# Mean square of the first RMS norm: from rows before the transpose to columns after it

**Profiler page.** How to read it: one execution, slowest core, us unless ns; L and a number is a source line. 1 busy time by engine, 2 the same in 40 slices (tenths; PEclk the granted TensorE clock), 3 DMA queues, 4 the chain that set the end, 5 groups by cost and what they waited for, 6 DMA issues and landing times.

```text
span 2090.6 us, 34145 instructions
## 1 busy us (share of the span) xinstructions
PE 1973.5 (94%) x11697; PEld 1871.8 (90%) x11697; DVE 1571.2 (75%) x2247; ACT 1072.6 (51%) x2053; POOL 408.8 (20%) x370
## 2 busy tenths in 40 slices
PE   7789899999998899999999889999999899999997
PEld 6788787787886699999999889999999799999997
DVE  6757767668688788788887857777777767777776
ACT  5565554644645555555555535444445544444443
POOL 3526646456485101000000001000000100000000
PEclk9889999999999999999999999999999999999999
DMA  6677676776865697757877866657757845555554
GB/s 186 198 195 246 195 230 213 222 250 191 250 197 173 186 331 252 232 189 249 264 231 250 290 196 203 187 168 230 235 182 241 264 149 175 176 176 178 177 176 127
DMA packets 368591, 442.17 MB, mean 212 GB/s; under 512 B 24640, under 2 KB 298592, under 8 KB 368448
## 3 DMA queue, kind: packets, MB, share of 16 engines
q1 hardware_dynamic: 366560, 434.64, 67.1%
q0 software_dynamic: 1888, 5.67, 0.8%
HBM read 346.00 MB, written 94.32 MB: 211 GB/s over the span
## 4 chain that ended last, share of the span: by engine, by line
PE 68%; DVE 13%; issue 7%; POOL 5%; ACT 4%; DMA 2%; SPq 0%; DVEq 0%; POOLq 0%; ACTq 0%
PE results L2106 20%; PE tail L2106 14%; PE scores_a L2106 13%; PE results L1887 10%; PE aux L2106 8%; DVE w_lo L1392 2%; DVE hn_lo L1539 1%; DVE xc L1451 1%; PE aux L2010 1%; POOL prob L942 1%; DMA out<-hid_y 1%; ACT w_hi L980 1%; DVE w_lo L1549 1%; POOL xrow L913 1%; DVE av L1582 1%
## 5 line engine op out<-in xcount | busy, mean ns | idle before, releaser
L1062 ACT ACTIVATE w_hi<-w_raw 128x512 fp32r<-128x512 f32 (+1 forms) x424 | 299.2, 729 | 342.1 <-PE results L2106 151.5
L1549 DVE TENSOR_TENSOR w_lo<-w_raw,w_hi 128x512 fp32r<-128x512 f32 (+1 forms) x424 | 342.3, 825 | 24.2 <-ACT w_hi L1062 23.8
L1887 PE MATMUL results<-xg_hi,w_hi 128*128 128x448 f32 (+1 forms) x560 | 212.2, 379 | 26.6 <-DVE w_lo L1392 21.0
L1887 PE MATMUL results<-xg_hi,w_lo 128*128 128x448 f32 (+1 forms) x560 | 201.8, 360 | 0.0
L1887 PE MATMUL results<-xg_lo,w_hi 128*128 128x448 f32 (+1 forms) x560 | 201.7, 360 | 0.0
L980 ACT ACTIVATE w_hi<-raw 128x1024 fp32r<-128x1024 f32 x110 | 116.5, 1059 | 163.8 <-PE results L1887 162.8
L2106 PE MATMUL results<-hn_hi,w_hi 128*128 128x348 f32 x576 | 187.3, 325 | 7.1 <-ACT held L1297 1.9
L1392 DVE TENSOR_TENSOR w_lo<-raw,w_hi 128x1024 fp32r<-128x1024 f32 x110 | 155.8, 1416 | 50.5 <-ACT w_hi L980 50.4
L2106 PE MATMUL results<-hn_lo,w_hi 128*128 128x348 f32 x576 | 185.3, 322 | 0.0
L2106 PE MATMUL results<-hn_hi,w_lo 128*128 128x348 f32 x576 | 185.3, 322 | 0.0
L2106 PE MATMUL scores_a<-hn_hi,w_hi 128*128 128x348 f32 x480 | 156.2, 325 | 0.7 <-DVE hn_lo L1539 0.4
(11 more groups left out here) (281 smaller groups left out, 5623.8 us busy)
## 6 DMA issues: line engine op xcount, KB each, us to landing
w_raw<-s_raw SPq DMA_DIRECT2D x120, 512.0 KB, 4.0
w_raw<-in_w_up SPq DMA_DIRECT2D x144, 256.0 KB, 3.9
w_raw<-in_w_down SPq DMA_DIRECT2D x144, 256.0 KB, 3.6
w_lo<-s_scratch SPq DMA_DIRECT2D x72, 512.0 KB, 4.2
w_hi<-s_scratch SPq DMA_DIRECT2D x144, 256.0 KB, 3.4
raw<-in_w_in SPq DMA_DIRECT2D x70, 512.0 KB, 5.1
s_raw<-xrow SPq DMA_DIRECT2D x46, 512.0 KB, 5.6
s_scratch<-w_lo SPq DMA_DIRECT2D x36, 512.0 KB, 5.4
```

The source lines that it names most:

```text
L1062: nc.scalar.activation(ring(w2_hi, u, ks[0], len(ks)), raw_slots(u, ks[0], len(ks)), ACT.Copy)\
L1549: nc.vector.tensor_tensor(w2_lo[u.s][:, PHYS[ks[0]]:PHYS[ks[0]] + len(ks), :], raw_slots(u, ks[0], len(ks)), ring(w2_hi.bitcast(F32), u, k ...
L1887: last = nc.tensor.matmul(out, wt, x(kx), start=(start and i == 0 and part == 0), stop=(stop and i == len(ks) - 1 and part == 2))
```

**Starting point.**

| what | value |
|---|---|
| median of 3 runs | 2090.36 us (2089.64 to 2092.69) |
| the profiled execution: its time, its span | 2092.69 us, 2090.6 us |
| TensorE matmul busy | 1973.5 us (94%) |
| VectorE busy | 1571.2 us (75%) |
| ScalarE busy | 1072.6 us (51%) |
| GpSimd busy | 408.8 us (20%) |
| chain that ended last, by engine | PE 68%, DVE 13%, issue 7%, POOL 5%, ACT 4% |

**Task.**

```python
def rmsnorm(x, g):
    xf = x.astype(jnp.float32)
    y = xf * lax.rsqrt(jnp.mean(xf * xf, axis=-1, keepdims=True) + EPS) * g.astype(jnp.float32)
    return y.astype(x.dtype)

def block(x, ...):
    xn = rmsnorm(x, norm_mix_g)
    z = xn @ w_in                      # q | k | v | u | gate, 1792 columns
    ...
    h = x + jnp.concatenate([attn_out, lru_out], axis=-1) @ w_out
    hn = rmsnorm(h, norm_ffn_g)
    y = h + jnp.square(jax.nn.relu(hn @ w_up)) @ w_down
```

**Modification.** Before, ScalarE squares x in rows (112 tokens on partitions, 1024 features along the free axis) and accumulates each row's sum. It takes the square root of these few sums, VectorE their reciprocal, ScalarE puts them on a diagonal, and TensorE multiplies ones by the diagonal, which leaves the factor of every token on all partitions; `deviation1` copies it. After, ScalarE squares the eight tiles of `xT` one by one, GpSimd adds them into `sumsq`, and one product of ones by `sumsq` gives the sums of all partitions; `deviation1` takes the square root of 128 x 448, and VectorE the reciprocal in place, ahead of the first `take_z`. The squares are interleaved with the high parts of x. (Declarations and semaphores left out.)

```diff
@@ GpSimd @@
+            def add_square(blk, c):
+                sums = blk.before(7)
+                pool.wait_ge(x_sq, blk.before(8) + c + 1)
+                if c == 1:
+                    nc.gpsimd.tensor_tensor(sumsq[:, 0:blk.n], sq[:, 0, 0:blk.n], sq[:, 1, 0:blk.n], ALU.add)\
+                      .then_inc(sum_done, 1)
+                else:
+                    pool.wait_ge(sum_done, sums + c - 1)
+                    nc.gpsimd.tensor_tensor(sumsq[:, 0:blk.n], sumsq[:, 0:blk.n], sq[:, c % 2, 0:blk.n], ALU.add)\
+                      .then_inc(sum_done, 1)
+            def sum_squares(blk):
+                for c in range(1, KT):
+                    add_square(blk, c)
...
@@ end of GpSimd's mix_block @@
+                if not blk.last:
+                    sum_squares(blk.next())
+
+            sum_squares(Block1(0))
             mix_block(Block1(0))
...
@@ ScalarE @@
-                nc.scalar.activation(rt[0:blk.xr, 0:D], x_rows(blk, r), ACT.Square, accum_out=rowstat[0:blk.xr, 0, r:r + 1])\
-                  .then_inc(row_sq, 1)
...
-                nc.scalar.activation(rowstat[m, 1, 0:blk.tiles], rowstat[m, 0, 0:blk.tiles], ACT.Sqrt, scale=1.0 / D,
-                                     bias=eps_t[m, 0:1]).then_inc(row_std, 1)
...
-                for r in rs:
-                    nc.scalar.activation(diag[m, r * blk.xr:(r + 1) * blk.xr], ident[m, 0:blk.xr], ACT.Copy,
-                                         scale=rowstat[m, 2, r:r + 1]).then_inc(diag_done, 1)
+            def square_x(blk, cs):
+                for c in cs:
+                    if c == 0:
+                        act.wait_ge(xt_copied, blk.before(8, 6) + 2 * blk.tiles)
+                    if c >= 2:
+                        act.wait_ge(sum_done, blk.before(7) + max(1, c - 2))
+                    nc.scalar.activation(sq[:, c % 2, 0:blk.n], xT[:, c, 0:blk.n], ACT.Square).then_inc(x_sq, 1)
...
@@ deviation1 @@
-                nc.scalar.activation(rstd[:, 0:blk.n], aux[:, 0, 0:blk.n], ACT.Copy).then_inc(std_done, 1)
+                nc.scalar.activation(rstd[:, 0:blk.n], aux[:, 0, 0:blk.n], ACT.Sqrt, scale=1.0 / D, bias=eps_t[:, 0:1])\
+                  .then_inc(std_done, 1)
...
@@ end of ScalarE's mix_block @@
                     copy_x(nxt, 0)
-                    square_row(nxt, 0)
                     step1(blk, Z1 + 3)
                     copy_x(nxt, 1)
-                    square_row(nxt, 1)
                     copy_x(nxt, 2)
-                    square_row(nxt, 2)
                     step1(blk, 18)
                     copy_x(nxt, 3)
-                    high_x(nxt, (0, 1))
-                    square_row(nxt, 3)
-                    row_deviation(nxt)
-                    step1(blk, 19)
-                    high_x(nxt, (2, 3, 4))
-                    step1(blk, 20)
-                    high_x(nxt, (5, 6, 7))
-                    row_diagonal(nxt, range(4))
+
+                    for unit, work in ((19, "s0 s1 h0 s2 h1 s3"), (20, "s4 h2 s5 h3 s6 h4"), (21, "s7 h5 h6 h7")):
+                        for item in work.split():
+                            (square_x if item[0] == "s" else high_x)(nxt, (int(item[1]),))
+                        if unit < 21:
+                            step1(blk, unit)
                     step1(blk, 21)
...
@@ ScalarE, first block @@
-            high_x(first, range(4))
-            split1(first, 1)
-            square_row(first, 1)
-            high_x(first, (4, 5))
-            square_row(first, 2)
-            high_x(first, (6, 7))
-            row_deviation(first)
-            row_diagonal(first, range(3))
+            for c in range(KT):
+                square_x(first, (c,))
+                high_x(first, (c,))
+                if c == 3:
+                    split1(first, 1)
...
@@ VectorE @@
-                nc.vector.reciprocal(rowstat[m, 2, 0:blk.tiles], rowstat[m, 1, 0:blk.tiles]).then_inc(row_inv, 1)
...
                 dve.wait_ge(std_done, blk.before(1) + 1)
+                link(nc.vector.reciprocal(rstd[:, 0:n], rstd[:, 0:n]))
                 for u in range(Z1):
                     take_z(blk, u)
...
@@ TensorE, sum_all1 @@
-                pe.wait_ge(diag_done, blk.before(4, 3) + blk.tiles)
+                pe.wait_ge(sum_done, blk.before(7) + 7)
                 if blk.first:
                     pe.wait_ge(const_set, 4)
-                for r in range(blk.tiles):
-                    at = slice(r * blk.xr, (r + 1) * blk.xr)
-                    last = nc.tensor.matmul(aux[:, 0, at], ones[0:blk.xr, :], diag[0:blk.xr, at], start=True, stop=True)
-                last.then_inc(sum_all, 1)
+                nc.tensor.matmul(aux[:, 0, 0:blk.n], ones[:, :], sumsq[:, 0:blk.n], start=True, stop=True).then_inc(sum_all, 1)
```

More of the change, by code:

```diff
@@ L87 @@
 K_SAMPLE = CHUNK + FIRST
-CHAIN1 = 40
+CHAIN1 = 41
 V_GMIX, V_GFFN, V_CW, V_CB, V_BA, V_BX, V_LAM, V_SC, V_SL = 0, 8, 16, 32, 36, 40, 44, 48, 60
@@ L293, in build_program @@
         sq = sb1("sq", [P, 2, B1])
-        diag = sb1("diag", [P, B1])
-        rowstat = sb1("rowstat", [P, 3, 4])
+        sumsq = sb1("sumsq", [P, B1])
         rstd = sb1("rstd", [P, B1])
@@ L378, in build_program @@
         x_in = [sem(f"x_in{r}") for r in range(4)]
-        xt_ready, xt_copied = sem("xt_ready"), sem("xt_copied")
-        row_sq, row_std, row_inv, diag_done = sem("row_sq"), sem("row_std"), sem("row_inv"), sem("diag_done")
+        xt_ready, xt_copied, x_sq, sum_done = sem("xt_ready"), sem("xt_copied"), sem("x_sq"), sem("sum_done")
         xg_hi_done, xg_lo_done = sem("xg_hi_done"), sem("xg_lo_done")
@@ L886, in _ @@
             nc.gpsimd.memset(ones[:, :], 1.0).then_inc(const_set, 1)
+            def add_square(blk, c):
[8 more added lines that the diff above has]
+                      .then_inc(sum_done, 1)
             def square_sums():
+                pool.wait_ge(sum_done, Block1(NB1).before(7) + 7)
                 pool.wait_ge(sums_out[2], 16 * Block1(NB1, last=True).sum_steps(2))
@@ L1002, in high_x @@
                                          scale=vec[:, V_GMIX + c:V_GMIX + c + 1]).then_inc(xg_hi_done, 1)
[L1004 to L1011, removed]
-                nc.scalar.activation(rt[0:blk.xr, 0:D], x_rows(blk, r), ACT.Square, accum_out=rowstat[0:blk.xr, 0, r:r + 1])\
-                  .then_inc(row_sq, 1)
-            def row_deviation(blk):
-                m = slice(0, blk.xr)
-                act.wait_ge(row_sq, blk.before(4, 3) + blk.tiles)
-                nc.scalar.activation(rowstat[m, 1, 0:blk.tiles], rowstat[m, 0, 0:blk.tiles], ACT.Sqrt, scale=1.0 / D,
-                                     bias=eps_t[m, 0:1]).then_inc(row_std, 1)
-            def row_diagonal(blk, rs):
-                m = slice(0, blk.xr)
-                act.wait_ge(row_inv, blk.before(1) + 1)
-                for r in rs:
-                    nc.scalar.activation(diag[m, r * blk.xr:(r + 1) * blk.xr], ident[m, 0:blk.xr], ACT.Copy,
-                                         scale=rowstat[m, 2, r:r + 1]).then_inc(diag_done, 1)
+            def square_x(blk, cs):
[5 more added lines that the diff above has]
+                    nc.scalar.activation(sq[:, c % 2, 0:blk.n], xT[:, c, 0:blk.n], ACT.Square).then_inc(x_sq, 1)
             def deviation2(b):
@@ L1219, in _ @@
             copy_x(first, 0)
-            square_row(first, 0)
             copy_x(first, 1)
@@ L1436, in take_z @@
                         ins.then_inc(freed, 1)
-            def row_inverse(blk):
-                m = slice(0, blk.xr)
-                dve.wait_ge(row_std, blk.before(1) + 1)
-                nc.vector.reciprocal(rowstat[m, 2, 0:blk.tiles], rowstat[m, 1, 0:blk.tiles]).then_inc(row_inv, 1)
             def convolve(blk, j):
@@ L1656, in mix_block @@
                             input_low(0, couple - 1)
-                    if nxt and couple == 2:
-                        row_inverse(nxt)
                     if nxt and couple >= 1:
@@ L1691, in _ @@
             low_x(first, range(4, KT))
-            row_inverse(first)
             dve.wait_ge(const_in, 5 * 16)
```

**Forecast.** Bound taken: the chain of waits through VectorE at phase one's start and four block boundaries. Terms 4.5 + 0.5 + 2.8 + 1 = 8.8 us slower, about 1 us absorbed, gave 2098 us, range 2091 to 2106.

**Effect.** Slower: a run takes 1.1% more time than it did.

The changed kernel took 2113.42 us (median of 4 runs, 2111.16 to 2114.36) against 2091.23 us for the kernel before: ratio 1.0108, 95% interval 1.0095 to 1.0120, some 22 us slower. Measured once more, beside the last two experiments and on their chip, it was 2110.53 us against 2091.48 us, ratio 1.0094 (1.0077 to 1.0111), 19.1 us slower. A single execution varies by several us (2111.16 to 2118.17 us over all ten of the changed kernel), so differences of 2 or 3 us between kernels stand on medians and not on one trace.

A forecast was written before the change was run, and what follows sets the result against it.

The forecast's parts named there:

- The reciprocal: VectorE, block start: 2.98 us, less idle 0.96 and 0.56, stalls TensorE's gates 1.5 us per middle block, 0.5 in the last.
- The adds: GpSimd's adds slow VectorE's low parts and splits at block ends: 0.7 us allowed at each of four boundaries, 2.8 us.
- The adds' own time: GpSimd, phase one: 1.24 us per add of 448 columns, 8.7 us for seven, done just before the sum is wanted.
- ScalarE: Phase one: freed time pays nothing, as it idled there; the boundary square root and table load hide behind low parts.
- the first block: Start of phase one: square sums are finished late and in series, costing 1 us.
- Absorption: Later waits on transfers and GpSimd were to absorb about 1 us of the 8.8 us summed.

The follow-up runs named there:

- the last two experiments: Changed kernel without the reciprocal and with one add of seven: 2092.51 us; kernel before with an unread reciprocal and seven unread adds: 2106.91 us.

**Why the prediction had the direction and missed the size.**

The forecast was 2098 us, 8 us slower, range 2091 to 2106; the change cost 22 us (2113.42 against 2091.23 us; 19 us when it was repeated). The main cause: two additions hold VectorE up at the block boundaries of phase one, a 2.94 us reciprocal at the start of the block and GpSimd's seven adds at the end of the one before, and TensorE waits for VectorE at both places. Put into the kernel before with nothing else changed, the reciprocal alone cost 5.9 us, the adds alone 7.0 us, and both together 15.4 us. With both taken out of the changed kernel (no reciprocal, one add of seven) it was 1.0 us above the kernel before.

**The reciprocal: right.** The prediction scaled 2.32 us for 348 columns to 2.98 us for 448, took off the two gaps of VectorE behind it (0.96 and 0.56 us), and charged 1.5 us in each middle block and 0.5 us in the last, 5.0 us in all. The instruction took 2.94 us and alone it cost 5.9 us (interval of the ratio 1.0013 to 1.0038, so 2.7 to 7.9 us). The stall is where it was put: the gate products of the three middle blocks wait for the convolution 1.59, 1.83 and 2.38 us where they had waited 0, 0.60 and 0.23 us, 1.7 us more in the mean, and those of the last block don't wait for it.

**The adds: right mechanism, far too small.** This is the step that failed. The prediction saw that VectorE's low parts run slower beside a busy GpSimd, and allowed 0.7 us per boundary, 2.8 us. The adds alone cost 7.0 us. A pair of low parts that lay clear of GpSimd (1.27 us) came to lie under the adds (3.05 us), 1.5 us each and not the 1.1 us that the same instruction had taken beside GpSimd's other work; the weight split ahead of the pair took 1.64 us in place of 1.23 us. By these two the next instruction of VectorE, `hacc`, which frees a bank that TensorE needs, came 2.2 us late, and 1.79 us of it reached TensorE as a wait. With the adds alone `hacc` came 1.9 us late and TensorE waited 1.41 us. So the slack was 0.45 us in both. The allowance of 0.7 us was not worked out from anything: the trace of before had the low parts at 0.62 and 1.11 us, and the path from them to `hacc` and TensorE was not followed.

**The adds' own time: too small.** Scaled from 1.92 us for 696 columns they were to take 1.24 us, 8.7 us in a series. The first took 1.16 us, the six behind it 1.53 us in the mean, and with ScalarE's squares between them the series ran from 424.70 to 436.29 us, 11.6 us. So it ran into the next three low parts as well, which began at 435.21 us (2.76 us where they had taken 1.85 us). It did end before TensorE wanted the sum, as forecast.

**ScalarE: right for the most part.** It gave nothing back and, by the median, cost next to nothing; the kernel with ScalarE's new order, one add and no reciprocal had a ratio of 1.0006 (0.9996 to 1.0015). The square root with its 1.28 us table load was ready before VectorE wanted it at the four boundaries. In the first block it was not: VectorE stood 3.14 us for it, where before it had stood 1.55 us for the copy.

```profile
27.86 1.95 DVE L1542 RECIPROCAL rstd<-rstd 128x288 f32<-128x288 f32 x1 [3.14 <-ACT rstd L1092]
```

The prediction gave the first block 1 us. Up to the next boundary the changed kernel lost 3.5 us (1.0 before the first sum and 2.5 behind it). Whose these are stays open: that boundary came 2.5 us late in the trace without the reciprocal and with one add, and 2.6 us late in that of the kernel before with both additions.

**Absorption: not seen.** About 1 us was to vanish in later waits on transfers and GpSimd. TensorE's wait for GpSimd's softmax products was 10.9 us over phase one, against 10.2 us before. Nor did the parts together come out below their sum: 15.4 us against 12.9 us added up. That excess of 2.5 us is within the intervals. It fits the wait for the convolution, 9.9 us with both against 7.9 us with the reciprocal alone and 2.8 us with the adds alone, while the wait for `hacc` was the same (9.3 and 9.2 us); that the two work on each other is likely but not shown. Taken out of the changed kernel one at a time, each gave back more than it cost alone: without the reciprocal it was 11.9 us above before, with one add of seven 10.7 us, and with everything in place 19 to 22 us.

What stays open: 3.6 us between the kernel before with both additions (2106.91 us) and the changed kernel (2110.53 us). Of this 0.9 us shows in the wait for `hacc` (10.2 against 9.3 us), which was 1.79 us a time with the adds paced by ScalarE and 1.41 us without. The longer series of adds and the late first square root are candidates for the rest, seen in the trace but not isolated; the intervals of the two kernels overlap.

**What to carry to other kernels.**

Work that goes to an idle GpSimd can be paid for by VectorE's instructions that lie beside it: name them, take their time beside a busy GpSimd from the trace, and follow the difference to the next thing on VectorE that TensorE waits for. Share of busy time says nothing here; GpSimd was at 20% and the adds alone cost 7.0 us. A statistic is best finished while it is small (here a reciprocal of 112x4 at 0.17 us before, of 128x448 at 2.94 us after), above all where it stands between two uses of one engine.

**What the runs showed of the hardware.**

VectorE slowed beside GpSimd's adds in some instructions and not in others. The low part, which reads two tiles in SBUF (`xT` and `xg_hi`), went from 0.63 to 1.5 us beside the adds, and the weight split, which reads two as well (`raw` and `w_hi`), from 1.23 to 1.64 us. `hacc`, which reads one result from PSUM and one tile, did not: two of them beside the adds took 1.14 us in the changed kernel (at 433.01 us). Its groups in the changed kernel and in the kernel before with the adds alone (mean ns behind the comma) are at 619 ns, against 622 ns in the kernel before.

```profile
L1478 DVE TENSOR_TENSOR hacc<-results,hacc 128x448 f32<-128x448 f32 x32 | 19.4, 619 | 24.6 <-PE results L1870 24.6
```

```profile
L1509 DVE TENSOR_TENSOR hacc<-results,hacc 128x448 f32<-128x448 f32 x32 | 19.5, 619 | 24.1 <-PE results L1903 24.1
```

The Trainium skill, page "SBUF — State Buffer", section "Who interferes with whom", has a VectorE instruction with two SBUF inputs contend with a GpSimd instruction that reads SBUF, and one with at most one SBUF input, outside VectorE's two-port modes, not. This case's traces agree, with the 1.5 against 0.63 us and the 1.14 us for two `hacc` above. GpSimd paid as well. With the adds alone in the kernel before, an add of 128x448 took 1.16 us ahead of VectorE's split and low parts, and 2.02 us beside them:

```profile
418.17 1.16 POOL L896 TENSOR_TENSOR sq<-sq,xT 128x448 f32<-128x448 f32 x1
419.40 2.02 POOL L896 TENSOR_TENSOR sq<-sq,xT 128x448 f32<-128x448 f32 x1
```

In the changed kernel the six later adds of a boundary took 1.53 us in the mean:

```profile
L894 POOL TENSOR_TENSOR sumsq<-sumsq,sq 128x448 f32<-128x448 f32 x24 | 36.7, 1528 | 4.9 <-ACT sq L1027 3.0
```
